# Key and sum loads of the attention heads, issued by ScalarE's hardware queue in place of GpSimd's

## The diff under test

The sixteen loads are issued by ScalarE. Keys of heads 0 and 1 go out in its work on the values, at the same count of finished products as before. Sums of head 0 go out after the fourth query head instead of before the queries, sums of head 1 after the eighth. In round h, keys of head h+2 go out before the exponentials of head h, and sums of head h+2 after them; GpSimd had issued both as soon as VectorE had read the scores of head h. GpSimd's other loads, and SyncE's program with its waits, stay as they were.

```diff
@@ gpsimd @@
-            load_keys(0)
-            load_keys(1)
             pool.wait_ge(nc_out, 16)
-            load_sums(0)
             for pair in range(FH // 2 - 1):
                 load_cache(pair)
             for n in (N_FQ - 2, N_FQ - 1):
                 wait_dense_read(pool, n)
-            load_sums(1)
@@
                 pool.wait_ge(sc_done, h - 1)
                 pool.wait_ge(sc_read, h - 1)
-                load_keys(h)
-                load_sums(h)
@@ scalar @@
                     if b != B_FEW:
                         value_rows(s, b)
+                    if s == 2 and b == FIRST - 1:
+                        for i in (len(FOX_ROWS) - 2, len(FOX_ROWS) - 1):
+                            wait_keys_stored(act, i)
+                        load_head_keys(act, 0)
+                        load_head_keys(act, 1)
@@
                 nc.scalar.activation(fqsq[:, h, :], dense(n)[:, OWN_S:MINE], ACT.Square).then_inc(dense_read[n % 2], 1)
+                if h == 3:
+                    act.wait_ge(nc_out, 16)
+                    load_head_sums(act, 0)
@@
-            act.wait_ge(nc_out, 16)
+            load_head_sums(act, 1)
             keys_high(0)
             root(rtq, P, FH + 1)
@@
                 if h + 1 < FH:
                     keys_high(h + 1)
+                if h + 2 < FH:
+                    act.wait_ge(sc_done, h + 1)
+                    load_head_keys(act, h + 2)
                 exps(h)
+                if h + 2 < FH:
+                    act.wait_ge(sc_read, h + 1)
+                    load_head_sums(act, h + 2)
                 for c in range(2):
                     gate(N_RG + 2 * h + 2 + c)
```

More of the change, by code:

```diff
@@ L586, in key_stores, with load_head_keys, load_head_sums @@
         return -(-block_rows(FOX_ROWS[i][1]) // SQUARE)
+    def load_head_keys(eng, h):
+        eng.dma_start(kTl[:, h % 2, :], fkTd[h]).then_inc(kT_in[h % 2], 16)
+    def load_head_sums(eng, h):
+        row = ncD[h:h + 1, 0:TOK].partition_broadcast(P).rearrange("p a t -> p (a t)")
+        eng.dma_start(ncb[:, h % 2, :], row).then_inc(ncb_in[h % 2], 16)
     def wait_keys_stored(eng, i):
@@ L742, in _ @@
             pool.dma_start(ncD, cum[:]).then_inc(nc_out, 16)
[L744 to L748, removed]
             def load_cache(pair):
```

## What the kernel has to compute

```python
qh, kh, vh = fq.transpose(0, 2, 1, 3), fk.transpose(0, 2, 1, 3), fv.transpose(0, 2, 1, 3)
c = jnp.cumsum(logf, axis=1).transpose(0, 2, 1)

def fox_attend(q, k, v, cq, ck, allowed):
    s = jnp.einsum('bhqd,bhkd->bhqk', q.astype(jnp.float32), k.astype(jnp.float32)) * (FOX_DIM ** -0.5)
    s = s + cq[..., :, None] - ck[..., None, :]
    s = jnp.where(allowed, s, NEG_INF)
    p = jax.nn.softmax(s, axis=-1)
    return jnp.einsum('bhqk,bhkd->bhqd', p, v.astype(jnp.float32))
```

## The kernel as it stood

| | us |
|---|---|
| median of 3 runs | 629.24 (629.17 to 631.93) |
| the profiled execution, its own time | 628.86 |
| its span, slowest core | 626.9 (all cores: 623.4 to 626.9) |

### Profiler output for the unedited kernel

How to read it: one execution, slowest core, us unless ns; L and a number is a source line. 1 busy time by engine, 2 the same in 40 slices (tenths; PEclk the granted TensorE clock), 3 DMA queues, 4 the chain that set the end, 5 groups by cost and what they waited for, 6 DMA issues and landing times.

```text
span 626.9 us, 10123 instructions; the slowest of 8 cores (623.4 to 626.9 us)
## 1 busy us (share of the span) xinstructions
PE 614.1 (98%) x4119; PEld 556.5 (89%) x4119; DVE 284.6 (45%) x694; ACT 190.5 (30%) x518; POOL 93.2 (15%) x166
## 2 busy tenths in 40 slices
PE   8999999999999999999999999999899999999997
PEld 6888787887767788899999999999799999999997
DVE  3789894643669575632152028655202333330000
ACT  4689532432311642302311254444110011110000
POOL 0113101002324544400002101222000010000000
PEclk8999999999999999999999999999999999999999
DMA  8985624434114533502028695799997999999400
GB/s 213 272 280 170 202 77 126 167 135 152 29 23 101 159 51 52 152 2 91 1 70 260 187 326 206 237 274 305 330 337 229 337 347 344 343 347 307 164 18 18
DMA packets 26718, 116.62 MB, mean 186 GB/s; under 512 B 5248, under 2 KB 6848, under 8 KB 17584
## 3 DMA queue, kind: packets, MB, share of 16 engines
q1 hardware_dynamic: 16800, 86.22, 41.5%
q0 software_dynamic: 9728, 29.75, 17.8%
q10 hardware_dynamic: 144, 0.00, 0.0%
HBM read 108.28 MB, written 7.48 MB: 185 GB/s over the span
## 4 chain that ended last, share of the span: by engine, by line
PE 85%; DVE 6%; DMA 5%; ACT 2%; issue 1%; SPq 0%; POOL 0%; DVEq 0%
PE banks L961 23%; PE banks L803 14%; PE banks L805 14%; PE banks L804 14%; PE banks L1108 9%; PE banks L998 3%; DMA few_fkT<-fox_keys_T 2%; PE banks L829 2%; PE banks L830 2%; DMA x_first_T<-x_first 2%; DVE normed_rows L1679 1%; DMA o_k<-normed_rows 1%; PE banks L986 1%; ACT row_squares L1265 1%; DVE fkT_stage L1650 1%
## 5 line engine op out<-in xcount | busy, mean ns | idle before, releaser
L803 PE MATMUL banks<-w_hi,x_first_lo 128*128 128x512 f32 (+1 forms) x192 | 70.0, 365 | 3.3 <-DVE x_first_lo L1527 1.8
L805 PE MATMUL banks<-w_hi,x_first_hi 128*128 128x512 f32 (+1 forms) x192 | 69.4, 362 | 0.0
L804 PE MATMUL banks<-w_lo,x_first_hi 128*128 128x512 f32 (+1 forms) x192 | 69.1, 360 | 0.0
L736 POOL DMA_DIRECT2D fox_keys_T<-fkT_stage x68 | 44.0, 654 | 86.4 <-DVE fkT_stage L1650 85.0
L803 PE MATMUL banks<-w_hi,x_rest_lo 128*128 128x512 f32 (+1 forms) x144 | 51.7, 359 | 0.0
L805 PE MATMUL banks<-w_hi,x_rest_hi 128*128 128x512 f32 (+1 forms) x144 | 51.5, 358 | 0.0
L804 PE MATMUL banks<-w_lo,x_rest_hi 128*128 128x512 f32 (+1 forms) x144 | 51.3, 356 | 0.0
L571 DVE TENSOR_TENSOR w_lo<-w_raw,w_hi 128x2048 fp32r<-128x2048 f32 (+2 forms) x24 | 37.2, 1576 | 28.9 <-ACT w_hi L566 28.8
L803 PEld LDWEIGHTS banks<-w_hi,x_first_lo 128*128 128x128 f32 x192 | 36.4, 190 | 9.5 <-DVE x_first_lo L1527 2.6
L805 PEld LDWEIGHTS banks<-w_hi,x_first_hi 128*128 128x128 f32 x192 | 36.4, 189 | 4.5
L804 PEld LDWEIGHTS banks<-w_lo,x_first_hi 128*128 128x128 f32 x192 | 36.5, 190 | 4.3
(11 more groups left out here) (338 smaller groups left out, 1242.2 us busy)
## 6 DMA issues: line engine op xcount, KB each, us to landing
w_raw<-w_own SPq DMA_DIRECT2D x21, 1024.0 KB, 19.4
w_plain<-w_own SPq DMA_DIRECT2D x21, 1024.0 KB, 18.6
w_extra<-w_own SPq DMA_DIRECT2D x18, 1024.0 KB, 18.2
w_raw<-w_strips SPq DMA_DIRECT2D x10, 1024.0 KB, 8.3
fkT_head<-fox_keys_T POOLq DMA_DIRECT2D x8, 536.0 KB, 5.8
neg_cumsum_bc<-neg_cumsum POOLq DMA_DIRECT2D x8, 536.0 KB, 9.2
fox_keys_T<-fkT_stage POOLq DMA_DIRECT2D x66, 64.0 KB, 2.5
w_raw<-w_fv SPq DMA_DIRECT2D x6, 688.0 KB, 6.1
```

What stands on the lines that cost most here:

```text
L736: pool.dma_start(rows, kTs[SQUARE * g:SQUARE * g + SQUARE, i % 2, :, 0:t]).then_inc(kT_out[i % 2], 16)
L803: nc.tensor.matmul(out, a_lo, b_hi, start=first, stop=False)
L804: nc.tensor.matmul(out, a_hi, b_lo, start=False, stop=False)
L805: return nc.tensor.matmul(out, a_hi, b_hi, start=False, stop=last)
```

## A guess before measuring

The prediction took PE to bound the kernel, hardly waiting where the change acts. To 629.24 us it added 0.4 us for SyncE's wait and 0 for the rounds and later sums, giving 629.6 us, range 627.7 to 632.4.

## Measured

Change in run time: +0.55%.

| | kernel before | changed kernel |
|---|---|---|
| median of 20 runs, us | 630.89 | 634.48 |
| profiled execution, its own time, us | 628.86 | 634.25 |
| its span, slowest core, us | 626.9 | 632.4 |
| spans of all cores, us | 623.4 to 626.9 | 622.0 to 632.4 |
| PE busy, us | 614.1 | 616.4 |

The change makes the kernel slower: ratio 1.0055, 95% interval 1.0043 to 1.0067, about 3.5 us. The kernel before was timed in 17 more runs beside the changed one; its median over all 20 is 1.65 us above that of the first three, and the ratio leaves out a few disturbed executions of both. The fastest core of the changed kernel, at 622.0 us, is faster than any core before; the slowest four, at 629.2 to 632.4 us, are slower than any.

What follows compares the result with a forecast made beforehand.

Steps and rivals of the forecast that it cites:

- GpSimd's issues are not on the path and nothing of PE's waits names the loads, so the gain is at most 2.4 us: PE from 330 us on: waits of 1.6 us for few_fkT and 0.8 us for low key part; gain 2.4 us.
- Two issues per round on ScalarE cost nothing: ScalarE's rounds: issues of some half a microsecond each delay exponentials and gates PE needs only next step; counted 0.
- The issue ahead of the first key cast fits in the root's 0.77 us of idle time: ScalarE ahead of the first head: issue for head 1's sums before the key cast at 371.32, covered by 0.77 us idle.
- The step that can cost is SyncE's wait for the sums of head 0: SyncE before unit U_RG+1: sums issued at 364.3 us, unit lands at 375.8, PE needs it at 377.73; 1.9 us left.
- I count 0.4 us for this, and 0 for the rounds: 0.4 us, chance-weighted, for three units and head 1's sums competing with unit U_RG+1; later sums and ScalarE's issues 0.
- The strongest way to slower, 633 us, by a late unit and a late root: Head 0's sums take 9 us, ScalarE's head 1 issue delayed, unit and root 3 to 4 us late; 633 us.

## Afterwards

### Why the prediction was wrong

Forecast was no change, 629.6 us, range 627.7 to 632.4; measured were 634.48 us and a ratio of 1.0055 (1.0043 to 1.0067).

The main cause: the change does not only move loads to another queue, it also issues the sums of head 0 some 25 us later, after the fourth query head. SyncE holds back one 1 MB unit of weights, and with it the three behind it, until these sums have landed. So these four units went out from 370.5 us on instead of 356.6. The last three landed at 383.4, 387.6 and 392.3 us, and so lay under the keys of head 2, asked for at 379.4. These took 10.5 us instead of 4.1; ScalarE waited 3.0 us for them, with the exponentials of head 1 behind them in its order; PE waited 2.0 us for the turned probabilities and then ran part of the next 5 us at the lower clock, about another 1.7 us. With the sums of head 0 alone put back to their early place, and fifteen loads left as in the change, the kernel took 0.9992 of the time before (0.9978 to 1.0005), while the change beside it took 1.0061. With the late sums alone put into the kernel before, every load still on GpSimd, it took 1.0089 (1.0059 to 1.0120). And with two of the four units of the changed kernel held until the keys of head 2 had landed, these took 3.4 to 5.0 us with the sums as late; the held units then delayed the keys of later heads, and the ratio of 1.0022 (0.9983 to 1.0061) decides nothing.

Point by point:

- *GpSimd's issues are not on the path and nothing of PE's waits names the loads, so the gain is at most 2.4 us.* Right as far as the runs go: with the sums of head 0 early, ScalarE's queue gave 0.9992 with an interval that holds 1. A third wait of PE, 0.3 us for fox_out_T, was left out of the count and stayed.
- *Two issues per round on ScalarE cost nothing.* Nothing contradicts it: most took 0.33 us, where half a microsecond was taken, and in the same run no cost is seen within its interval.
- *The issue ahead of the first key cast fits in the root's 0.77 us of idle time.* Right: the idle time is 0.77 us after the change too.
- *The step that can cost is SyncE's wait for the sums of head 0.* The place was right. The sums took 5.5 us where 4.8 were taken, and the first held unit landed at 376.6 us, 0.8 us after the forecast and in time: no wait of PE for weights stands in the trace.
- *I count 0.4 us for this, and 0 for the rounds.* This is the step that failed. It asked only whether the late unit would be late for its own use. It did not ask what the three units behind it would lie under. They were named only as competitors of the first unit, together with head 1's sums, while the load that was hurt was the keys of head 2, issued 9 us later. The rounds were put at 0 because PE needs ScalarE's work only a step later: a half microsecond of issuing fits into that, but the landing of the keys was not looked at. In the kernel before they landed at 380.03 + 4.1 = 384.1 us and were cast at 385.23, 1.1 us later. In the changed kernel ScalarE was free to cast them 7.6 us after it had asked for them, and they took 10.5.
- *The strongest way to slower, 633 us, by a late unit and a late root.* The time was near by luck: the sums took 5.5 us, the unit came in time, and the root's idle time stayed 0.77 us. The chance of 0.16 for slower rested on this way, and the time came by another.

By the Trainium skill, "DMA: Bandwidth & Descriptors", in "Issuing engines are not separate DMA queues", transfers started by ScalarE, SyncE or GpSimd run on the same 16 DMA engines and interleave, and another issuing engine saves only time on the issuing side. The runs agree: the keys of head 2 took 10.5 us on ScalarE's queue and 12.1 us on GpSimd's under the late burst, and 4.5 and 4.1 us where the burst had gone, or all but its last 1.3 us.

What stays open: how the loss divides between the wait and the clock on cores other than the one that was read, and whether the hardware queue is worth anything here once the placement is kept. The ratio of 0.9992 with its interval does not tell it from nothing.

### What to carry to other kernels

A semaphore that one queue waits for only to keep order among transfers ties it to the issue time of a load elsewhere: before moving that load, read what is held behind it and write down the whole interval in which those transfers will be in flight, then every load issued in that interval with its slack. Here the late transfers came in time for their own use and cost most under another load. When a change moves loads to another queue and shifts one of them in time, put the one back in time first; that run told the two apart at once.

### What was unexpected of the hardware

- A wait of PE of 2.0 us was followed by a fall of the granted clock from 1.00 to 0.68 as a mean of 4 us; with the late sums and all loads on GpSimd, where PE waited 5.9 us, two stretches of 4 us stood at 0.59 and 0.56. The clock added about 1.7 us to the shorter wait.
- A 536 KB load landed in 4.5 us from ScalarE's hardware queue and in 4.1 us from GpSimd's software queue when at most the end of a burst lay under it. An issue took 0.33 us on ScalarE for the most part, and 0.53 to 0.58 us on GpSimd.
- Three 1 MB weights under way made the 536 KB keys take 10.5 us. The keys, asked for 7.6 us after the last unit, landed 2.4 us before it: the queues share rather than stand in line.
- With the same program, the cores fell apart: 57.8 us on the best and 64.6 us on the worst for the same stage; ScalarE waited 1.0 us for the keys of head 2 on the first and 3.8 us on the second. The chip's time is the worst core's.
